# Two layers with differential attention: the second layer's scores in two parts with their own PSUM banks, four weight chunks' low parts per layer on GpSimd, and values, conv taps and high parts at other places

**Profiler page.** How to read it: one execution, slowest core, us unless ns; L and a number is a source line. 1 busy time by engine, 2 the same in 40 slices (tenths; PEclk the granted TensorE clock), 3 DMA queues, 4 the chain that set the end, 5 groups by cost and what they waited for, 6 DMA issues and landing times.

```text
span 2113.5 us, 26503 instructions
## 1 busy us (share of the span) xinstructions
PE 2040.2 (97%) x11156; PEld 1739.0 (82%) x11156; DVE 1270.3 (60%) x1696; ACT 795.1 (38%) x1117; POOL 72.4 (3%) x81
## 2 busy tenths in 40 slices
PE   6999999999999999999999999999998999999998
PEld 5989888778788888887888888888787787888887
DVE  7466866867657885727546455464689645344343
ACT  4333334584343455534113122132536534132231
POOL 0000000000120000020000000001100010000001
PEclk9999999999999999999999999999999999999999
DMA  8643523525322531222333232232353122232221
GB/s 290 224 159 120 213 86 129 186 90 188 131 100 74 162 92 70 70 82 98 111 111 120 90 120 100 100 122 105 112 167 90 70 90 89 91 100 100 100 95 65
DMA packets 54054, 249.18 MB, mean 118 GB/s; under 512 B 6224, under 2 KB 12512, under 8 KB 35504
## 3 DMA queue, kind: packets, MB, share of 16 engines
q1 hardware_dynamic: 52048, 242.41, 33.4%
q10 hardware_dynamic: 1296, 2.63, 0.3%
q0 software_dynamic: 592, 2.46, 0.3%
HBM read 232.53 MB, written 12.06 MB: 116 GB/s over the span
## 4 chain that ended last, share of the span: by engine, by line
PE 85%; DVE 9%; ACT 3%; issue 2%; DMA 1%; POOL 0%; ACTq 0%; DVEq 0%; POOLq 0%
PE banks L1957 70%; DVE small L1351 2%; PE banks L1981 1%; PE banks L1982 1%; PE banks L1983 1%; PE banks L652 1%; PE banks L531 1%; ACT whi_f L2107 1%; PE banks L643 1%; DVE wlo_f L2317 1%; DVE ntx L2351 1%; PE banks L607 1%; PE banks L606 1%; PE banks L608 1%; PE banks L2013 1%
## 5 line engine op out<-in xcount | busy, mean ns | idle before, releaser
L1957 PE MATMUL banks<-hxh,whi_f 128*128 128x512 f32 (+1 forms) x1464 | 585.4, 400 | 24.3 <-ACT hxh L2136 7.5
L1957 PE MATMUL banks<-hxh,wlo_f 128*128 128x512 f32 (+1 forms) x1464 | 569.7, 389 | 0.0
L1957 PE MATMUL banks<-hxl,whi_f 128*128 128x512 f32 (+1 forms) x1464 | 555.2, 388 | 0.2 <-DVE hxl L2386 0.2
L2317 DVE TENSOR_TENSOR wlo_f<-raw_f,whi_f 128x2048 fp32r<-128x2048 f32 x133 | 304.9, 2293 | 181.4 <-ACT whi_f L2107 181.2
L2107 ACT ACTIVATE whi_f<-raw_f 128x2048 fp32r<-128x2048 f32 x133 | 253.7, 1907 | 308.3 <-PE banks L1957 290.1
L1957 PEld LDWEIGHTS banks<-hxh,whi_f 128*128 128x128 f32 x1464 | 276.1, 189 | 86.6 <-issue 27.5
L1957 PEld LDWEIGHTS banks<-hxh,wlo_f 128*128 128x128 f32 x1464 | 275.8, 188 | 57.9
L1957 PEld LDWEIGHTS banks<-hxl,whi_f 128*128 128x128 f32 x1464 | 274.9, 188 | 58.0 <-issue 1.9
L1957 PE MATMUL banks<-fxh,whi_f 128*128 128x512 f32 (+1 forms) x528 | 205.6, 389 | 2.1 <-DVE cT L1495 1.1
L1957 PE MATMUL banks<-fxh,wlo_f 128*128 128x512 f32 (+1 forms) x528 | 204.2, 387 | 0.0
L1957 PE MATMUL banks<-fxl,whi_f 128*128 128x512 f32 (+1 forms) x528 | 203.5, 385 | 0.0
(11 more groups left out here) (340 smaller groups left out, 3129.3 us busy)
## 6 DMA issues: line engine op xcount, KB each, us to landing
raw_f<-in_wst SPq DMA_DIRECT2D x133, 1024.0 KB, 4.9
mvr<-in_mst SPq DMA_DIRECT2D x120, 512.0 KB, 5.8
stack<-qk_parts SPq DMA_DIRECT2D x36, 192.0 KB, 6.6
x_kept<-xT SPq DMA_DIRECT2D x2, 2048.0 KB, 8.6
raw_f<-in_wst SPq DMA_DIRECT2D x8, 384.0 KB, 5.9
xT<-x_kept SPq DMA_DIRECT2D x2, 1536.0 KB, 8.7
qk_parts<-qk_h SPq DMA_DIRECT2D x3, 768.0 KB, 3.8
qk_parts<-qk_l SPq DMA_DIRECT2D x3, 768.0 KB, 3.6
```

What stands on the lines that cost most here:

```text
L1957: last = pe.matmul(o, (wh, wl)[w][:, k, c, :], r[part][:, k, :], start=(k == order[0] and parts is not LOW and (w, part) == (0, 0)), stop= ...
L2317: dve.tensor_tensor(wlo[r][:], raw[r][:], whi[n % 2 if n > N_FIRST else n][:].bitcast(F32), ALU.subtract).then_inc(w_lo, 1)
```

**Timings so far.**

- measured time, median of 3 runs: 2116.89 us (2112.39 to 2120.92)
- the profiled execution's own time: 2115.37 us
- its span: 2113.5 us, TensorE clock granted 0.998
- TensorE matmul busy: 2040.2 us (97% of the span)
- TensorE weight load busy: 1739.0 us (82%), overlapping
- VectorE busy: 1270.3 us (60%)
- ScalarE busy: 795.1 us (38%)
- GpSimd busy: 72.4 us (3%)

**Reference program.**

```python
def diff_attention(q1, q2, k1, k2, v, lam, lam_init, subln_g):   # 4 heads, q of 32, v of 64
    def one_block(qs):                                           # 128 queries, all keys
        qb1, qb2 = qs
        p1 = jax.nn.softmax(jnp.einsum('bqhd,bkhd->bhqk', qb1, k1) * scale, axis=-1)
        p2 = jax.nn.softmax(jnp.einsum('bqhd,bkhd->bhqk', qb2, k2) * scale, axis=-1)
        return jnp.einsum('bhqk,bkhd->bqhd', (p1 - lam * p2), v)
    ...
    return rms_norm_2(o, subln_g) * (1.0 - lam_init)

def token_mixers(z, k1, k2, v, ...):
    a_val, a_gate, q, _, _, u, sv, bg, cg, xin = z       # z = hx @ w_in, ten parts
    y_a = conformer_conv(a_val, a_gate, ...)             # 31 depthwise taps, layer norm, silu
    y_b = diff_attention(q1, q2, k1, k2, v, ...)
    y_c = spatial_gating(u, sv, ...)                     # 128x128 mix of tokens in 4 groups
    y_d = short_conv_mixer(bg, cg, xin, conv_d_w)        # 3 taps
    return jnp.concatenate([y_a, y_b, y_c, y_d], axis=-1) @ w_out
```

**Modification.** In the second layer (`l == 1`) the two halves of a unit's scores get separate areas of PSUM (`score_parts`); maxima and exponentials go part by part, and each part's area is released by itself. The accumulators of that layer's chunks 5 to 9 move to two banks, and the turned and the value areas move as well. Its values stand one slot earlier, and at a slot the scores come before the values. In this layer ScalarE scales a unit's output ahead of the next exponential instead of between the two. In each layer GpSimd makes the low parts of chunks 6 to 9; VectorE no longer does. ScalarE makes the high parts of the chunks after 6 later, at marked places between units, instead of right after an eviction. The second layer does more taps of the long convolution ahead of the units (14 and 15 instead of 11 and 11) and two in a unit in place of three or none; in the first layer the rule for the units changes likewise. The matmuls of the spatial mix go through the token blocks first and through the two column halves inside.

```diff
 class Plan:
+        self.parts = 1 if l == 0 else 2
...
+    def counted(self, v, part=1):
+        return self.u0 + self.parts * v + (part + 1 if self.parts == 2 else 1)
...
     def values(self, v):
-        return self.start(v) + 4
+        return self.start(v) + (4 if self.per == 5 else 3)
...
         score = flat[:, 2560:4096]
+        score_parts = [flat[:, 1024:1792], flat[:, 2048:2816]]
+        def places(l):
+            if l == 0:
+                return [acc[:, c, 0:T] for c in range(2)], score, turned, vals
+            return [banks[:, c, :] for c in range(2)], flat[:, 1024:2816], flat[:, 3072:3840], flat[:, 3840:3968]
... (TensorE, scores)
-                else:
-                    pe.wait_ge(q_e, u0 + v)
+                elif l == 0:
+                    pe.wait_ge(q_e, p.counted(v - 1))
+                if l:
+                    for i, o in enumerate(score_parts):
+                        if v:
+                            pe.wait_ge(q_e, p.counted(v - 1, i))
+                        q = st[:, i, j * P:(j + 1) * P]
+                        pe.matmul(o[:, 0:T], q, st[:, 2 + i, 0:T], start=True, stop=True)
+                        pe.matmul(o[:, T:TX], q, st[:, 2 + i, T:TX], start=True, stop=True).then_inc(q_s, 1)
+                    return
... (TensorE, s_mixed)
-                    for g in (2 * c, 2 * c + 1):
-                        half = 64 * (g % 2)
-                        for j in range(nj):
+                    for j in range(nj):
+                        for g in (2 * c, 2 * c + 1):
+                            half = 64 * (g % 2)
... (TensorE, fill)
                 for v in range(p.units):
                     if g == p.scores(v):
                         scores(v)
+                for v in range(p.units):
                     if g == p.values(v):
                         values(v)
... (ScalarE, evict)
                 if c and j < 9:
-                    split(n + 2)
+                    weights_due()
+                    due[0] = n + 2
+            due = [None]
+            def weights_due():
+                if due[0] is not None:
+                    split(due[0])
+                due[0] = None
... (ScalarE, exp)
+                if part == 0 or p.parts == 2:
+                    act.wait_ge(q_m, p.counted(v, part))
                 if part == 0:
-                    act.wait_ge(q_m, u0 + v + 1)
...
-                if part:
+                if part or p.parts == 2:
                     ins.then_inc(q_e, 1)
... (ScalarE, run; weights_due() also ahead of and behind the steps after the first units)
                 for v in range(v0, v1):
+                    if v > v0 and not two:
+                        scaled(v - 1)
                     if v + 1 < v1:
                         exp(v + 1, 0)
-                    if v > v0:
+                    if v > v0 and two:
                         scaled(v - 1)
                     if v + 1 < v1:
                         exp(v + 1, 1)
                     if p.turned(v) < 80:
                         out(v)
+                    weights_due()
... (VectorE)
-                    conv((7, 9)[j - 3] if two else 11)
+                    conv((7, 9)[j - 3] if two else (14, 15)[j - 3])
...
-                if c and j < 8:
-                    due[0] = n + 2
-            due = [base + 6]
-            def weights_due():
-                if due[0] is not None:
-                    split(due[0])
-                due[0] = None
... (VectorE, maxima)
-                dve.wait_ge(q_s, u0 + v + 1)
+                if l:
+                    for i, s in enumerate(score_parts):
+                        dve.wait_ge(q_s, p.counted(v, i))
+                        dve.tensor_reduce(dnm[:, z + i:z + i + 1], s, AX_X, ALU.max, negate=True).then_inc(q_m, 1)
+                    return
+                dve.wait_ge(q_s, p.counted(v))
... (VectorE, run)
                 maxima(v0)
-                weights_due()
                 for v in range(v0, v1):
...
-                    splits = due[0] is not None
-                    weights_due()
                     if v0 == 0:
-                        conv(0 if splits else 3)
+                        conv(3 if v < more else 2)
... (VectorE; chunk 10 stays with it, behind GpSimd's)
+            def own_split():
+                dve.wait_ge(w_lo, base + N_WIN - N_FIRST)
+                split(base + N_WIN)
... (GpSimd)
+            def weights_low(n):
+                pool.wait_ge(w_lo, n - N_FIRST)
+                pool.wait_ge(w_hi, n + 1 - N_FIRST)
+                pool.tensor_tensor(wlo[w_place(n)][:], raw[w_place(n)][:], whi[n % 2][:].bitcast(F32), ALU.subtract
+                                   ).then_inc(w_lo, 1)
...
                 pool.dma_start(bsg[:], sgb[l]).then_inc(ld_sg, 16)
+                for n in range(C_L + l * N_L + 6, C_L + l * N_L + N_WIN):
+                    weights_low(n)
```

More of the change, by code:

```diff
@@ L586, in layer @@
             u0 = p.u0
+            half_of, score, turned, vals = places(l)
             def rotated(b, n):
@@ L758, in layer @@
                         by_token(n, 1, (2 * c, 2 * c + 1, 4 + c)[:per],
-                                 lambda b: acc[:, c, CW * (b % 2):CW * (b % 2) + CW] if b < 4 else ctx_acc[:, b - 4, :],
+                                 lambda b: half_of[c][:, CW * (b % 2):CW * (b % 2) + CW] if b < 4 else ctx_acc[:, b - 4, :],
                                  at).then_inc(acc_ready[c], 1)
@@ L770, in layer @@
                             pe.wait_ge(ctx_out, j - 5)
-                        last = step(n, j % 2, k, c, own, order, lambda r: ctx_acc[:, c, :] if r[2] else acc[:, c, 0:T])
+                        last = step(n, j % 2, k, c, own, order, lambda r: ctx_acc[:, c, :] if r[2] else half_of[c])
                         if tail and i < 4:
@@ L928, in evict @@
                         act.activation(svn[:, 4:6, :], ctx_acc, ACT.Copy).then_inc(ctx_out, 1)
-                    act.activation(svn[:, 2 * c:2 * c + 2, :].rearrange("p b f -> p (b f)"), acc[:, c, 0:T], ACT.Copy
+                    act.activation(svn[:, 2 * c:2 * c + 2, :].rearrange("p b f -> p (b f)"), half_of[c], ACT.Copy
                                    ).then_inc(acc_free[c], 1)
@@ L941, in evict @@
                         act.activation(dst[:, :, oc:oc + TC], ctx_acc, ACT.Copy).then_inc(ctx_out, 1)
-                    act.activation(dst[:, c, o:o + T], acc[:, c, 0:T], ACT.Copy).then_inc(acc_free[c], 1)
+                    act.activation(dst[:, c, o:o + T], half_of[c], ACT.Copy).then_inc(acc_free[c], 1)
                 if c and j < 9:
-                    split(n + 2)
+                    weights_due()
[5 more added lines that the diff above has]
+                due[0] = None
             done = [0]
@@ L963, in exp @@
                 if w == TX:
-                    ins = act.activation(pv[:, part, :], score[:, part * TX:part * TX + TX], ACT.Exp,
+                    src = score_parts[part] if l else score[:, part * TX:part * TX + TX]
+                    ins = act.activation(pv[:, part, :], src, ACT.Exp,
                                          bias=dnm[:, z + part:z + part + 1], accum_out=dls[:, z + part:z + part + 1])
@@ L1210, in layer_dve @@
             u0 = p.u0
+            half_of, score, turned, _ = places(l)
             for o, w in ((0, 15), (T + 15, 30), (TX + 45, 15))[:3 if two else 2]:
@@ L1298, in evict @@
                                           ).then_inc(ctx_out, 1)
-                    dve.tensor_tensor(cx[:, c, 1:1 + T], acc[:, c, 0:T], cx[:, c, 1:1 + T], ALU.mult
+                    dve.tensor_tensor(cx[:, c, 1:1 + T], half_of[c], cx[:, c, 1:1 + T], ALU.mult
                                       ).then_inc(acc_free[c], 1)
@@ L1306, in evict @@
                                           ).then_inc(ctx_out, 1)
-                    dve.tensor_tensor(dconv[:, c, 0:T], acc[:, c, 0:T], dconv[:, c, 0:T], ALU.mult
+                    dve.tensor_tensor(dconv[:, c, 0:T], half_of[c], dconv[:, c, 0:T], ALU.mult
                                       ).then_inc(acc_free[c], 1)
-                if c and j < 8:
-                    due[0] = n + 2
-            due = [base + 6]
-            def weights_due():
-                if due[0] is not None:
-                    split(due[0])
-                due[0] = None
             short = [(tap, c) for tap in range(3) for c in range(2)]
@@ L1361, in combine @@
                 z, n = 4 * (v % 2), 4 if ctx_ else 2
-                dve.wait_ge(q_e, u0 + v + 1)
+                dve.wait_ge(q_e, p.counted(v))
                 if v >= 2:
@@ L1458, in layer_dve @@
             run(p.cut, p.units, late={p.cut: lambda: short_conv(0), p.cut + 1: lambda: short_conv(1),
-                                         p.cut + 2: lambda: split(base + N_WIN), p.cut + 3: lambda: sub_norm(0)})
+                                         p.cut + 2: own_split, p.cut + 3: lambda: sub_norm(0)})
             upto(80)
@@ L1706, in load_stack @@
                 else:
```

(4 more changed lines are left out.)

**Forecast.** TensorE was taken to bound the kernel, with some 27 us of idle time to regain. About 8 us in the second layer and 3 us in the first, 11 in all, gave 2116.9 to 2106 us, 8 times in 10 between 2096 and 2117.

**After the run.** Change in run time: +0.22%.

The changed kernel takes 2123.81 us (median of 15 runs, 2118.91 to 2126.83), the kernel before 2120.2 us on the same chip (15 runs): ratio 1.0022, 95% interval 1.0012 to 1.0032. The change made the kernel slightly slower, where 11 us less were forecast.

A forecast was written before the change was run, and what follows sets the result against it.

The forecast's parts named there:

- the second layer's shorter loop of scores, maxima and exponentials: Second layer's attention: about 0.9 us of reduction and 1.1 us of exponential leave each of 16 units; about 8 us gained.
- a VectorE freed of low parts in the first layer: First layer's attention: without four low parts and with later high parts, 2 to 3 us of TensorE's 12.0 us idle return.
- the regrouped mixing matmuls: Matmuls of the spatial mix, put in a new order: may give 1 us.
- GpSimd's low part: Low part on GpSimd: up to 6.1 us, eight times 0.77 us for 128x256; hidden, since a chunk lasts over 20 us.
- The way to slower: High and low parts too late, TensorE waiting some 2 us at each of eight chunks, gains halved: about 2128 us; slower 0.07.
- The scores' wait for the exponentials: Second layer, TensorE: 6.2 us of waiting before; with two score parts scores hardly wait, 4 to 6 us back.
- the transposes' wait for the scaled output: Second layer, TensorE: 5.8 us before; values a slot earlier and scaling ahead of the exponential bring back 3 to 4 us.
- fewer low parts on VectorE: Second layer: fewer low parts of 2.29 us each take away long single stalls, part of the scores' 6.2 us wait.

**Why the prediction was wrong.**

**What it said.** It forecast 2106 us, 11 us less: 8 us from the second layer's shorter loop of scores, maxima and exponentials, 2 to 3 us from a VectorE freed of low parts in the first layer, 1 us from the regrouped mixing matmuls. The changed kernel took 2123.8 us, 0.22% more than before.

**The main cause: GpSimd's low parts held VectorE off.** A low part is what rounding leaves of a chunk of weights, one subtraction over 128x2048. The kernel with the whole change but the low parts, which VectorE made again, took 2109.8 us: 0.44% less than before (interval 0.30 to 0.58%), about 9 of the 11 us forecast. Against that kernel, the eight low parts on GpSimd (and the convolution taps' new rule for the units, which went with them in every run and was not tried by itself) turn a gain of 0.44% into a loss of 0.22%, about 14 us. The trace shows how. GpSimd's subtraction of 128x2048 takes 4.58 us; a convolution tap on VectorE, with two inputs in SBUF, that meets it takes 4.77 us instead of 1.04 and ends just after GpSimd does. Four taps met one: 4.77 and 4.53 us in the first layer, 5.10 and 4.73 in the second, where a tap takes 0.74. GpSimd's subtraction took the same 4.6 us whether a tap met it or not. Behind the four taps TensorE stood still for 3.46, 2.23, 1.33 and 1.32 us, and none of these stalls is left when VectorE makes the low parts. The second layer's taps with the low parts on GpSimd and on VectorE (minimum, median, maximum ns):

```profile
L1296 DVE SCALAR_TENSOR_TENSOR aconv<-gpad,vecs,aconv x60: 740/744/5102, 1545.4 to 1651.8; 128x512 f32<-128x512 f32 x60
```

```profile
L1296 DVE SCALAR_TENSOR_TENSOR aconv<-gpad,vecs,aconv x60: 743/748/752, 1536.9 to 1628.8; 128x512 f32<-128x512 f32 x60
```

The Trainium skill has this on the page "SBUF — State Buffer": by its section "Who interferes with whom" a VectorE instruction with two SBUF inputs contends with a GpSimd instruction that reads SBUF, and by its section "SBUF: two separate sides" the one that starts first keeps the other out for its whole length. The trace agrees: a 128x1536 reduction of PSUM that ran into a low part in the first layer took its usual 1.76 us, and the tap behind it 4.77. The Trainium skill's page "GPSIMD Engine Reference", section "Elementwise — side-by-side cycle accounting", gives 4497 ns on GpSimd and 2293 on VectorE for an fp32 addition of two tensors with 2048 elements per partition; measured here for the subtraction are 4.58 and 2.29 us.

**The step that failed.** The prediction asked of GpSimd's low part only whether it came in time for TensorE ("a chunk lasts over 20 us here, so it should stay hidden"). It did: it took 4.58 us against the 6.1 allowed, and no wait of TensorE for a low part of GpSimd stands in the trace. What was left out is that the work, off the critical path itself, takes something from VectorE, which is on it. In the sum VectorE was only relieved, of low parts of 2.29 us each, and what the move costs VectorE was put at nothing without a reason. It lost 3.5 to 4.4 us at each tap that met a low part, in the chain from a unit's maxima to its transposes, for which TensorE then waited. The way to slower that was named, weights that come late, didn't happen.

**The second layer: right.** From a matmul ahead of the second layer's attention (1534.1 us in the kernel before) to one behind it (1707.9 us), the execution before took 173.8 us, the changed one 168.6, and the one with the low parts on VectorE 165.9. That is 5.1 us gained of the 8 forecast, and 7.9 without GpSimd's part. The scores' wait for the exponentials fell from 6.2 to 1.8 us; the transposes' wait for the scaled output (5.8 us) is gone, and the 2.7 us that stand in its place are the two stalls behind the held-off taps, since they too are gone with the low parts on VectorE. One reason given was not needed: the forecast put part of the scores' gain down to fewer low parts on VectorE, but with all of them there the scores waited 1.2 us. With only the second layer changed, GpSimd's part included, the kernel took 2116.0 us, 0.17% less than before (0.04 to 0.30%).

**The first layer: wrong in sign.** The forecast took 2 to 3 us back from a VectorE without four low parts and from later high parts. A stretch between two fixed matmuls around this layer's attention took 216.7 us before and 227.2 us after, in one profiled execution of each; about 3 of these 10.5 us are differences of the clock, for with the first layer's code as before the same stretch took 219.5 us in another kernel's execution. With the first layer's low parts back on VectorE it took 219.9. Putting back the first layer's low parts alone brought the kernel from a ratio of 1.0022 to 0.9992, some 6 us. ScalarE's later high parts have a share in this, as far as the runs show only together with GpSimd: with early high parts and GpSimd's low parts kept, the ratio was 0.9997, with one long stall (2.7 us) left instead of two. With the low parts on VectorE, early and late high parts gave 0.9983 and 0.9992, no difference beyond the intervals. In the kernel before, GpSimd's low parts in the first layer alone cost 0.15% (0.03 to 0.27%). Nor did the late high parts bring the gain: with all low parts on VectorE, TensorE was idle for 12.4 us in the 200 us around this layer's attention, 12.0 before.

**The mixing matmuls: right in sign, twice the size.** The 48 matmuls of the first layer's mix took 4.29 us from first to last before and 2.84 after, the second layer's 32 took 2.57 and 1.97: 2.0 us for a forecast of 1.

**What the clock adds.** TensorE's granted clock, averaged over the runs, is 0.9952 before (35 runs), 0.9917 after (15 runs), and 0.9955 with all low parts on VectorE (12 runs). As an estimate, span times the missing share is 10.1, 17.5 and 9.5 us, so of the 14 us between the last two about 8 are clock. In the profiled execution the clock went to its lower level, 1.2 GHz, as each of the two long stalls of the first layer ended; the windows that hold the ends of these stalls have the clock in the third column from the right:

```profile
760.00:770.00 10.00, 8.37 (x48) 7.50 (x49) 6.99 (x9) 5.59 (x14) 0.00 (x0) 0.83 0.01 2
800.00:810.00 10.00, 7.92 (x45) 7.31 (x46) 7.71 (x9) 5.35 (x12) 0.00 (x0) 0.83 0.00 0
```

That these stalls bring the 8 us is not shown. In the same execution the clock fell at other places too, two of them (at 611 and 631 us) ahead of the attention that the change touches. And a stall doesn't always do it: the first wait for an eviction in this stage, 2.1 us in both kernels, was followed by a clock of 0.83 in the changed kernel's execution and of 1.00 in the one before. So a single trace can't divide the 8 us among the stalls, and that division stays open.

The second layer's low parts alone cost some 0.36% in the runs, or 7.6 us (0.9992 with only the first layer's low parts back on VectorE, 0.9956 with all of them), while their stage was only 2.7 us longer in the traces. The clock makes up most of the rest: its mean is 0.9931 in the first of these two kernels, which by the same estimate is 14.6 us and 5 us more than in the second. Why it is lower stays open, for in the profiled execution of that kernel the clock did not fall at the second layer's two stalls.

**What to carry to other kernels.**

Before elementwise work goes to an idle GpSimd, list what VectorE does at the same time: each instruction with two inputs in SBUF may be held off for the whole GpSimd instruction, here 3.5 to 4.4 us for 2.29 us of work taken over. Cutting the GpSimd instruction into four pieces capped one wait here but repeated it, and moved the ratio only from 1.0022 to 1.0005. When a change has several parts, price and try them apart: here one part hid a gain of 0.44% made by the others.

**What the runs showed of the hardware.**

GpSimd's 128x2048 subtraction and VectorE's instructions with two SBUF inputs excluded each other for whole instructions: a tap of 1.04 us took 4.77, while a reduction from PSUM kept its 1.76 us. They took turns when GpSimd's work was cut into four: three of the four two-input instructions that met the pieces in one unit took 0.8 to 1.0 us more (2.07, 1.06 and 1.99 us for 1.04, 0.22 and 1.02), and GpSimd's four pieces took 6.49 us together for 4.58 in one, since the two in the middle took 2.03 us each instead of 1.27. The granted clock of TensorE, at 97% busy, still differed between the changed kernel and the one with all low parts on VectorE by 0.4% on average, by the estimate above about 8 of the 14 us between them.
